# Residual scaling moved from VectorE to GpSimd, and one strided tile for the sample convolution state

## The diff under test

The eight products fT * rpost of each boundary are issued by GpSimd instead of VectorE; VectorE waits for each through the semaphore `fr_s`. In GpSimd's program the boundaries stand around the work on the value pages. The tiles `cin`, `xnew` and `cout` become one tile `xs4` with four rows for each channel and sequence: the load writes rows 0 to 2, ScalarE row 3, and the store reads rows 1 to 3. The two copies into `cout` and their semaphore fall away, and the store is issued once all new rows are there, ahead of the stores of the group states.

```diff
--- before.py
+++ after.py
@@ -125,10 +125,8 @@
     zq = at("zq", [P, 2, T], q0 + 32960)
     rg = at("rg", [P, NG, T], O_F)
     s0 = O_HID + 49152
-    cin = at("cin", [P, NCONV, NB, 3], s0)
-    xnew = at("xnew", [P, NCONV, NB], s0 + 2304)
+    xs4 = at("xs4", [P, NCONV, NB, 4], s0)
     xsm = at("xsm", [P, NCONV, NB, 4], s0 + 3072)
-    cout = at("cout", [P, NCONV, NB, 3], s0 + 3072)
     xsc = at("xsc", [P, NCONV, NB], s0 + 6144)
     pcv = at("pcv", [P, NCONV, 3], s0 + 6912)
     slr = at("slr", [P, P], s0 + 7200, F32R)
@@ -236,7 +234,6 @@
     osq_s, on_mm, on_rd, or_s, ox_s, ohi, olo, cf_s, p1_s = (sem(n) for n in (
         "o_sq", "o_mm", "o_sum_read", "o_r", "o_normed", "o_hi", "o_lo", "coefs_ready", "map1_scaled"))
     pw_s = sem("page_products")
-    cs_s = sem("convstate_ready")
     st_out, fin_out, kv_out, y_out = sem("conv_rows_out"), sem("final_state_out"), sem("kv_out"), sem("y_out")
     hs_out = [sem("hs_out0"), sem("hs_out1")]
     block = ctx.enter_context(nc.Block())
@@ -305,7 +302,7 @@
         sp.dma_start(wdr[:, :, :], wdt).then_inc(in_par, 16)
         for s in range(2, RAW):
             sp.dma_start(raw[:, s, :], wblk[s, :, :]).then_inc(raw_in[s], 16)
-        sp.dma_start(cin[:, :, :, :], conv_in).then_inc(cs_in, 16)
+        sp.dma_start(xs4[:, :, :, 0:3], conv_in).then_inc(cs_in, 16)
         sp.dma_start(ptile[:, :], ptab).then_inc(pt_in, 16)
 
         def stream(a, b):
@@ -318,12 +315,11 @@
 
         sp.wait_ge(cv, NCONV)
         sp.dma_start(pconv, pcv[:, :, :]).then_inc(st_out, 16)
+        sp.wait_ge(taken, NCONV)
+        sp.dma_start(sconv, xs4[:, :, :, 1:4]).then_inc(st_out, 16)
         for g in range(NG):
             sp.wait_ge(h_s, NCH * (g + 1))
             sp.dma_start(pssm[:, g, :], hst[:, NCH - 1, :]).then_inc(fin_out, 16)
-            if g == 0:
-                sp.wait_ge(cs_s, 1)
-                sp.dma_start(sconv, cout[:, :, :, :]).then_inc(st_out, 16)
 
         sp.wait_ge(y_s, NPAIR)
         sp.wait_ge(fin_out, 16 * NG)
@@ -385,6 +381,12 @@
 
     @block.gpsimd
     def _(pool):
+        def scale_output(p):
+
+            pool.wait_ge(rp_s, p + 1)
+            for m in range(KT):
+                pool.tensor_tensor(fT[:, m, :], fT[:, m, :], rpost[:, :], ALU.mult).then_inc(fr_s, 1)
+
         pool.wait_ge(r0, 1)
         pool.wait_ge(hg_s, KT)
         for t in range(1, KT, 2):
@@ -416,15 +418,19 @@
             if q % 3:
                 pool.wait_ge(g_r, q // 4 + 1)
                 pool.tensor_tensor(yT[:, q, :], yT[:, q, :], rg[:, q // 4, :], ALU.mult).then_inc(g_n[1], 1)
-        pool.wait_ge(sa_s, 1)
-        for b in range(NB):
-            one, two = vtile[:, 2 * b % 4, :, :], vtile[:, (2 * b + 1) % 4, :, :]
-            for pg, x in enumerate((one, two)):
-                pool.wait_ge(vp_in[(2 * b + pg) % 4], 16 * (b // 2 + 1))
-                pool.tensor_tensor(x, x, satt[:, pg, :].rearrange("p (h b) -> p h b", h=AH)[:, :, b:b + 1]
-                                   .broadcast_to([P, AH, P]), ALU.mult).then_inc(pw_s, 1)
-            pool.wait_ge(pw_s, 2 * b + 2)
-            pool.tensor_tensor(one, one, two, ALU.add).then_inc(pv_s, 1)
+        for p in range(3):
+            scale_output(p)
+            if p == 1:
+                pool.wait_ge(sa_s, 1)
+                for b in range(NB):
+                    one, two = vtile[:, 2 * b % 4, :, :], vtile[:, (2 * b + 1) % 4, :, :]
+                    for pg, x in enumerate((one, two)):
+                        pool.wait_ge(vp_in[(2 * b + pg) % 4], 16 * (b // 2 + 1))
+                        pool.tensor_tensor(x, x, satt[:, pg, :].rearrange("p (h b) -> p h b", h=AH)[:, :, b:b + 1]
+                                           .broadcast_to([P, AH, P]), ALU.mult).then_inc(pw_s, 1)
+                    pool.wait_ge(pw_s, 2 * b + 2)
+                    pool.tensor_tensor(one, one, two, ALU.add).then_inc(pv_s, 1)
+        scale_output(3)
 
 
     @block.tensor
@@ -852,7 +858,7 @@
             g = 2 * (m % 2)
             A(xr[:, m % 2, 3:3 + HALF], G[g][:, 0:HALF], ACT.Copy).then_inc(xr_in, 1)
             A(xr[:, m % 2, 3 + HALF:3 + SEQ], G[g + 1][:, 0:SEQ - HALF], ACT.Copy).then_inc(xr_in, 1)
-            A(xnew[:, m, :], G[g + 1][:, SEQ - HALF:HALF], ACT.Copy).then_inc(taken, 1)
+            A(xs4[:, m, :, 3], G[g + 1][:, SEQ - HALF:HALF], ACT.Copy).then_inc(taken, 1)
             highs(m + 1 + HIS)
             if m:
                 silu_tile(m - 1)
@@ -1166,7 +1172,7 @@
 
             v.wait_ge(taken, b)
             for k in range(4):
-                own(TT(xsm[:, a:b, :, k], cin[:, a:b, :, k] if k < 3 else xnew[:, a:b, :],
+                own(TT(xsm[:, a:b, :, k], xs4[:, a:b, :, k],
                        pc("conv_w", 24 * k + a, b - a).unsqueeze(2).broadcast_to([P, b - a, NB]), ALU.mult))
             own(v.tensor_reduce(xsc[:, a:b, :], xsm[:, a:b, :, :], AXX, ALU.add))
             TT(xsc[:, a:b, :], xsc[:, a:b, :], pc("conv_b", a, b - a).unsqueeze(2).broadcast_to([P, b - a, NB]),
@@ -1266,9 +1272,6 @@
                 ssd_out(n - 1)
             if g == 0:
                 sample_conv(17, NCONV)
-                v.wait_ge(scv, 3)
-                own(v.tensor_copy(cout[:, :, :, 0:2], cin[:, :, :, 1:3]))
-                v.tensor_copy(cout[:, :, :, 2], xnew[:, :, :]).then_inc(cs_s, 1)
             if g + 1 < NG:
                 x_dt(g + 1, 0)
                 x_dt(g + 1, 1)
@@ -1331,9 +1334,7 @@
                 STT(aL[:, m, :], hT[:, m, :], pc(gpre, m), aH[:, m, :].bitcast(F32), ALU.mult, ALU.subtract
                     ).then_inc(alo, 1)
 
-            v.wait_ge(rp_s, p + 1)
             for m in range(KT):
-                TT(fT[:, m, :], fT[:, m, :], rpost[:, :], ALU.mult).then_inc(fr_s, 1)
                 v.wait_ge(fr_s, 8 * p + m + 1)
                 STT(hT[:, m, :], fT[:, m, :], pc(gpost, m), hT[:, m, :], ALU.mult, ALU.add).then_inc(h_n, 1)
                 if m and p < 3:
```

## What the kernel has to compute

```python
def rmsnorm(x, g):
    xf = x.astype(jnp.float32)
    y = xf * lax.rsqrt(jnp.mean(xf * xf, axis=-1, keepdims=True) + RMS_EPS)
    return (y * g.astype(jnp.float32)).astype(x.dtype)

def causal_dwconv(xbc, buf, w, b):
    length = xbc.shape[1]
    xpad = jnp.concatenate([buf.astype(xbc.dtype), xbc], axis=1)
    acc = b + xpad[:, 0:length] * w[0]
    for k in range(1, SSD_D_CONV):
        acc = acc + xpad[:, k:k + length] * w[k]
    return jax.nn.silu(acc), xpad[:, -(SSD_D_CONV - 1):]
...
            hs = hs + rmsnorm(ys, ssd_norm_post[j])
...
            hp = hp + rmsnorm(diff_out(op, lam_init, attn_subln[j], attn_w_o[j]), attn_norm_post[j])
...
        hp = hp + rmsnorm(squared_relu_mlp(rmsnorm(hp, mlp_norm_pre[i]), mlp_w_up[i], mlp_w_down[i]), mlp_norm_post[i])
```

## Where the time went without the edit

| | |
|---|---|
| median of three runs | 1720.12 us |
| the profiled execution's own time | 1724.73 us |
| its span | 1723.0 us |
| TensorE busy (mean granted clock) | 1563.0 us, 91% (0.941) |
| VectorE busy | 1005.2 us, 58% |
| ScalarE busy | 656.2 us, 38% |
| GpSimd busy | 171.5 us, 10% |
| DMA queue of SyncE | 44,066 packets, 158.25 MB, 26.7% of 16 engines |
| chain of waits, by engine | TensorE 70%, VectorE 21%, issue 3% |

### Its profile

The page is one execution under the profiler, slowest core; times in us unless marked ns, Lnnn a source line. Parts: engine busy times, 40 slices in busy tenths (PEclk is TensorE's granted clock), DMA queues, the critical chain, the costliest instruction groups (busy, mean ns, idle before and its releaser), DMA issues.

```text
span 1723.0 us, 28518 instructions
## 1 busy us (share of the span) xinstructions
PE 1563.0 (91%) x11978; PEld 1468.0 (85%) x11978; DVE 1005.2 (58%) x1373; ACT 656.2 (38%) x1301; POOL 171.5 (10%) x122
## 2 busy tenths in 40 slices
PE   6999788996897999999997999857687999999995
PEld 6999566996897999999996999833377999999995
DVE  6677889899626443234346347988845543234434
ACT  4434222897434331133224322345544332133321
POOL 1001577001200000000000000043400000000000
PEclk9999999998897999999997999968788999999998
DMA  4222000555121222222221332623111222222221
GB/s 158 87 83 90 27 7 13 184 220 184 62 97 51 87 99 86 98 87 99 86 99 62 100 120 90 206 87 123 49 37 62 86 87 99 86 99 87 99 86 50
DMA packets 44194, 160.08 MB, mean 93 GB/s; under 512 B 5026, under 2 KB 5410, under 8 KB 43810
## 3 DMA queue, kind: packets, MB, share of 16 engines
q1 hardware_dynamic: 44066, 158.25, 26.7%
HBM read 142.07 MB, written 16.16 MB: 92 GB/s over the span
## 4 chain that ended last, share of the span: by engine, by line
PE 70%; DVE 21%; issue 3%; ACT 2%; DMA 2%; POOL 1%; SPq 0%; DVEq 0%; ACTq 0%
PE GP L433 21%; PE GP L435 21%; PE GP L434 21%; DVE hT L1338 1%; DVE wL L1120 1%; DVE fT L1336 1%; DVE misc L1486 1%; DVE kq L1439 1%; DVE hs L1289 1%; DVE hc L1292 1%; DVE yss L1293 1%; DVE osq L1544 1%; DVE aL L1331 1%; PE GP L562 1%; DVE probs L1503 1%
## 5 line engine op out<-in xcount | busy, mean ns | idle before, releaser
L433 PE MATMUL GP<-aH,wH 128*128 128x260 f32 x1920 | 556.2, 290 | 33.8 <-DVE aL L1331 23.3
L435 PE MATMUL GP<-aH,wL 128*128 128x260 f32 x1920 | 551.0, 287 | 0.0
L434 PE MATMUL GP<-aL,wH 128*128 128x260 f32 x1920 | 549.6, 286 | 0.0
L433 PE MATMUL GP<-hidH,wH 128*128 128x260 f32 x1536 | 440.4, 287 | 4.9 <-DVE hidL L1304 4.8
L435 PE MATMUL GP<-hidH,wL 128*128 128x260 f32 x1536 | 436.1, 284 | 0.0
L434 PE MATMUL GP<-hidL,wH 128*128 128x260 f32 x1536 | 434.8, 283 | 0.0
L433 PEld LDWEIGHTS GP<-aH,wH 128*128 128x128 f32 x1920 | 369.7, 193 | 41.9 <-issue 28.2
L1120 DVE TENSOR_TENSOR wL<-wraw,wH 128x1024 fp32r<-128x1024 f32 x216 | 265.1, 1228 | 195.5 <-ACT wH L823 195.0
L434 PEld LDWEIGHTS GP<-aL,wH 128*128 128x128 f32 x1920 | 370.2, 193 | 0.1
L435 PEld LDWEIGHTS GP<-aH,wL 128*128 128x128 f32 x1920 | 370.3, 193 | 0.0
L823 ACT ACTIVATE wH<-wraw 128x1024 fp32r<-128x1024 f32 x216 | 229.0, 1060 | 291.3 <-PE GP L435 290.4
(11 more groups left out here) (255 smaller groups left out, 1728.4 us busy)
## 6 DMA issues: line engine op xcount, KB each, us to landing
wraw<-wblk SPq DMA_DIRECT2D x216, 512.0 KB, 3.3
hs<-ssm_in SPq DMA_DIRECT2D x16, 512.0 KB, 3.7
sssm<-hs SPq DMA_DIRECT2D x16, 512.0 KB, 3.5
ktile<-kcache SPq DMA_DIRECT2D x16, 512.0 KB, 3.7
vtile<-vcache SPq DMA_DIRECT2D x16, 512.0 KB, 4.3
hT<-x_t SPq DMA_DIRECT2D x4, 520.0 KB, 5.3
kt_out<-kT SPq DMA_DIRECT2D x1, 2080.0 KB, 10.8
vt_out<-vT SPq DMA_DIRECT2D x1, 2080.0 KB, 10.1
```

Of the source, the lines that this page charges most:

```text
L433: pe.matmul(out, lh, rh, start=first, stop=False)
L434: pe.matmul(out, lh, rl, start=False, stop=False)
L435: return pe.matmul(out, ll, rh, start=False, stop=last)
```

## On the chip

Run time went up by 3.9%.

The kernel after takes 1787.83 us (median of four runs, 1785.55 to 1789.57), beside 1719.44 us before: ratio 1.0393, 95% interval 1.0365 to 1.0421, so 68 us slower. The profiled execution has a span of 1784.6 us (1723.0 before; that execution was the slowest of the four before, so the spans differ by less than the medians).

A forecast was written before the change was run, and what follows sets the result against it. VectorE was taken to set the pace at the four residual boundaries. Products cost 11.5 us, later starts and handshakes about 2, saved copies gave back about 0.7, so +13, with state transfers hidden: 1733 us, range 1722 to 1775.

The forecast's parts named there:

- The price of a short run into HBM: Convolution-state store: 24,576 runs of 12 bytes at 17.5 ns each, 27 us for the transfer, hidden.
- The chain behind it: Store issued near 180 us ends near 207, before VectorE needs the first state block stored at about 221.
- One price for both directions: Convolution-state load and store: both priced at 17.5 ns a run, 27 us for a transfer.
- The load at the start: Strided state load: ends near 42 us, before block 5 of the weights is pressing, so hidden.
- The two engines do take turns: Residual boundaries: VectorE and GpSimd alternate, 1.74 us a pair, of which GpSimd's product is 1.05.
- 11.5 us plus 2 for later starts: Four boundaries: moved products cost 11.5 us, later starts and handshakes about 2; rival of overlapping engines gives 1701 us.
- the 2.9 forecast: Each residual boundary: eight products, each costing 1.05 us instead of 0.69, lose 2.9 us.
- Slower was called likeliest: Whole kernel: chances 0.72 slower, 0.18 within 0.5%, 0.10 faster.
- a risk from 40 ns a run on: State transfers: at 40 ns or more a run, weights and state would wait tens of us; kept in the range.

## Looking back

### Why the prediction was wrong

**The main cause.** The strided store of the convolution state from SBUF (the memory that the engines work on) into HBM (the chip's main memory) moves 24,576 runs of 12 bytes and takes 95.6 us instead of 2.1, and the store of the first group's state, behind it in SyncE's queue, lands 80.5 us after its issue instead of 2.4. VectorE needs the group state's buffer and waits 59.8 us, and TensorE waits 56.7 us for VectorE. With the strided load and store alone, and the products on VectorE, the kernel was 3.64% slower, of the change's 3.93%.

**The price of a short run into HBM was the step that failed.** The prediction took 17.5 ns a run from one small store (144 packets for 36 KB in 128 rows of 288 bytes), so 27 us for the strided store, and called it hidden. It took 62 to 68 ns a run, 95.6 to 104.3 us. Nine packets an engine tell little of 1,536 in a row, and 288 bytes little of 12; which of the two made the difference was not tried. The chain behind it was seen rightly: the store issued near 180 us, the first state's buffer needed near 221, no wait if the store has ended by then. The same sum with 95.6 us gives an end at about 276 us and a wait of about 55, and the trace shows 278.0 and 59.8.

**One price for both directions was a second fault.** The strided load was priced at 27 us as well. It landed in 23.6 us (10.4 for the contiguous load), its packets took 9.4 ns each on an engine in mid-transfer where those of the store took 59, and with the strided load alone the time stayed the same (ratio 0.9996). The same runs of the same tile took 16.7 us from SBUF to SBUF. Only the write into HBM was slow; why it is, stays open. The Trainium skill, "DMA: Bandwidth & Descriptors", "Why small descriptors are slow (HBM only)", says that transfers from SBUF to SBUF do not suffer the penalty of small descriptors. The 16.7 us beside 95.6 agree with that, but such runs are not free on the chip either: the same bytes left in 2.1 us as contiguous rows. And the load, which also touches HBM, was about as cheap as the transfer on the chip, so here the measurement decides: in this kernel it is the direction that matters.

**The load at the start cost nothing** of the kernel's time, as predicted.

**The two engines do take turns**, as predicted. GpSimd's products came every 1.70 us while VectorE worked beside them, and VectorE's 0.75 us instructions took 1.75. The Trainium skill, "SBUF — State Buffer", "Who interferes with whom", states it as a rule: a VectorE instruction with two SBUF inputs contends with a GpSimd instruction that reads SBUF, and the trace agrees. **Its size was forecast too large.** With the products alone on GpSimd the kernel was 0.36% slower (0.17 to 0.55%), 6 to 7 us; the forecast for them was 11.5 us plus 2 for later starts. At the last boundary, where only VectorE and GpSimd work, 2.6 us were lost, near the 2.9 forecast. At the three others only 0.9, 1.9 and 1.4 us reached the end, although VectorE's own work at the first grew from 18.2 to 20.9 us, from rpost's start to the first sum behind the low parts. The forecast let every microsecond of VectorE count, and left out what TensorE's clock was at that point: in the kernel before, TensorE went on at the lower clock (granted 0.50, so 1.2 of 2.4 GHz) for 2.6 us behind the last low part; with the products moved, it had the full clock 0.4 us before the last low part was done. In the five microseconds behind that part its mean granted clock was 0.74 before and 1.00 with the products moved, worth about 1.2 us of the 2.7 as an estimate, by the count of its matmuls (34 and 44, of 0.12 us). The rest of the difference at this boundary, and the other two, were not worked out.

**The range and the chances.** Slower was called likeliest, but by the smaller of the two causes, so the right direction was in good part luck. The larger cause was named as a risk from 40 ns a run on. The prediction's own dates say otherwise: from 180 to 221 us there is room for 41/1,536 us = 27 ns a run, 40 ns is already a wait of 20 us, and the upper end of the range, 1775 us, is reached at 54 ns. At 62 ns the same sum gives 1733 + 54 = 1787 us, outside it.

### What to carry to other kernels

Before a copy on an engine is replaced by a strided DMA, count the runs: here two copies of 0.65 us together stood against 24,576 runs, and the write of these into HBM took 95 us. Gather on the chip, by an engine or by a DMA into a contiguous tile (16.7 us here, off the path), and store contiguous rows; and look at what stands behind a long transfer in its queue, since here engines waited for that and not for the transfer itself. A queue of its own for that transfer took back 39 of the 68 us (1749.26 us instead of 1787.83), and not the rest. An engine that idles is not free help when its instructions and the busy engine's both read two tiles of SBUF: one product moved cost 1.0 us of VectorE's time instead of 0.7.

### What was not expected of the hardware

Runs of 12 bytes cost 9.4 ns each per DMA engine from HBM to SBUF, 11 ns from SBUF to SBUF, and 59 to 68 ns from SBUF to HBM. SyncE's issue of the next store behind them lasted 66.2 us instead of 0.34. A queue of its own let stores of 256 KB pass the short runs in 34.4 and 35.0 us, instead of 80.5 us behind them in one queue, but not in the 2.4 us that they take without short runs. The Trainium skill, "DMA: Bandwidth & Descriptors", "Queues, rings and completion order", says that each DMA engine goes round-robin between the queue rows that have work; the 34.4 and 35.0 us agree with sharing of this kind, and show that it is not free.
